# Convolution's partitions reordered from phase by channel to channel by phase: shuffle in and read back over 128 partitions in one transfer each, read back per channel tile

**Trace summary.** One profiled execution on the slowest core, in us unless ns is written; L12 is line 12 of the kernel. 1 busy time (PEld: TensorE's weight loads), 2 busy tenths in 40 slices (PEclk: granted clock), 3 DMA queues, 4 the chain that ended last, 5 costly groups with the idle time before them and its releaser, 6 DMA issues.

```text
span 1602.4 us, 23896 instructions; the slowest of 8 cores (1584.5 to 1602.4 us)
## 1 busy us (share of the span) xinstructions
PE 1479.8 (92%) x8572; PEld 724.3 (45%) x8572; DVE 752.6 (47%) x1266; ACT 446.2 (28%) x646; POOL 50.3 (3%) x106
## 2 busy tenths in 40 slices
PE   4889964899899999999998999999999999999995
PEld 1345563454343444444444445554344444444442
DVE  2443333466557453443556546545525261615356
ACT  3523343344210101111044544643010101010244
POOL 0000000000000000000000000000000000000000
PEclk9899985889999999999999999999999999999997
DMA  8357699901034021211202766552303040211013
GB/s 203 90 112 177 146 188 183 141 1 27 1 71 108 12 53 27 53 27 33 47 1 54 132 106 123 107 111 52 76 4 76 1 79 1 56 24 27 0 76 141
DMA packets 52222, 118.21 MB, mean 74 GB/s; under 512 B 6943, under 2 KB 34079, under 8 KB 44142
## 3 DMA queue, kind: packets, MB, share of 16 engines
q0 software_dynamic: 12672, 68.43, 23.9%
q1 hardware_dynamic: 39438, 48.27, 12.5%
HBM read 162.36 MB, written 24.44 MB: 117 GB/s over the span
## 4 chain that ended last, share of the span: by engine, by line
PE 79%; DMA 7%; DVE 5%; SPq 4%; issue 3%; ACT 3%; DVEq 0%; ACTq 0%; POOLq 0%
PE ps L372 64%; PE ps L399 5%; PE ps L549 4%; SPq L1519 3%; PE ps L384 2%; DMA csc<-STG 2%; DVE XT L1084 1%; PE ps L467 1%; DVE HT L973 1%; DMA CH<-csc 1%; DMA gsc<-GST 1%; DMA XT<-xt 1%; DMA RA<-w_pw 1%; PE ps L429 1%; ACT L740 1%
## 5 line engine op out<-in xcount | busy, mean ns | idle before, releaser
L372 PE MATMUL ps<-HT,RB 128*128 128x512 bf16 x3328 | 733.7, 381 | 4.4 <-DVE XT L1084 2.8
L372 PEld LDWEIGHTS ps<-HT,RB 128*128 128x128 bf16 x3328 | 323.2, 98 | 391.3 <-issue 12.9
L372 PE MATMUL ps<-HID,RB 128*128 128x512 bf16 (+1 forms) x1760 | 331.1, 344 | 19.5 <-DVE XT L1084 16.0
L1084 DVE TENSOR_TENSOR XT<-ps,XT 128x512 f32<-128x512 f32 (+1 forms) x480 | 267.6, 594 | 46.8 <-PE ps L372 46.5
L372 PEld LDWEIGHTS ps<-HID,RB 128*128 128x128 bf16 x1760 | 150.1, 98 | 197.4 <-issue 40.3
L1077 DVE TENSOR_TENSOR HID<-ps,SGB 128x512 bf16<-128x512 f32 (+1 forms) x110 | 64.1, 597 | 245.1 <-PE ps L372 222.0
L1077 DVE TENSOR_TENSOR HID<-ps,SG 128x512 bf16<-128x512 f32 (+1 forms) x110 | 64.0, 596 | 228.0 <-PE ps L372 198.8
L806 ACT ACTIVATE SGB<-ps 128x512 f32<-128x512 f32 (+1 forms) x110 | 57.1, 522 | 362.5 <-PE ps L372 361.4
L806 ACT ACTIVATE SG<-ps 128x512 f32<-128x512 f32 (+1 forms) x110 | 57.2, 522 | 354.2 <-PE ps L372 341.5
L399 PE MATMUL ps<-HT,RA 128*128 128x512 bf16 x512 | 122.8, 397 | 16.7 <-DMA RA<-w_pw 9.9
L732 ACT ACTIVATE HT<-XT 128x1024 bf16<-128x1024 f32 (+1 forms) x58 | 79.0, 1377 | 101.1 <-DVE XT L1084 48.1
(11 more groups left out here) (144 smaller groups left out, 867.1 us busy)
## 6 DMA issues: line engine op xcount, KB each, us to landing
RB<-w_in POOLq DMA_DIRECT2D x16, 1024.0 KB, 10.9
RB<-w_gate POOLq DMA_DIRECT2D x10, 1024.0 KB, 12.0
RB<-w_up POOLq DMA_DIRECT2D x10, 1024.0 KB, 7.6
RB<-w_down POOLq DMA_DIRECT2D x10, 1024.0 KB, 7.7
csc<-STG SPq DMA_DIRECT2D x16, 544.0 KB, 7.2
RB<-w_out POOLq DMA_DIRECT2D x8, 1024.0 KB, 13.1
y_p<-YF SPq DMA_DIRECT2D x8, 1024.0 KB, 3.9
XT<-xt SPq DMA_DIRECT2D x6, 1024.0 KB, 17.3
```

Source lines behind the costliest of these rows:

```text
L372: ins = pe.matmul(PS[b][:, :cols], w, x, start=(i == 0), stop=(i == len(pairs) - 1))
L1084: dve.tensor_tensor(out=xtile(t, m), in0=PS[banks.of[("dm", l, s, t, m)]][:, :w], in1=xtile(t, m), op=ALU.add).then_inc(*n.tick("xd", l, s ...
```

**Timings so far.**

| | us |
|---|---|
| median of 3 runs (lowest to highest) | 1606.98 (1604.29 to 1617.38) |
| the profiled execution: its time | 1604.47 |
| the profiled execution: span of the slowest core (core 6) | 1602.4 |
| TensorE busy in the span | 1479.8 (92%) |
| VectorE busy | 752.6 (47%) |
| ScalarE busy | 446.2 (28%) |
| SyncE's DMA queue: 39,438 packets, 48.27 MB | 12.5% of 16 engines' span |

**Task.**

```python
def _conv_mixer(h, ctx, w_pw1, b_pw1, w_dw, b_dw, ln_g, ln_b, w_pw2, b_pw2):
    a = h @ w_pw1 + b_pw1                                        # (B, L, 2D), D = 1024
    glu = a[..., :D_MODEL] * jax.nn.sigmoid(a[..., D_MODEL:])
    full = jnp.concatenate([ctx.astype(glu.dtype), glu], axis=1) # 30 rows of context, then L
    conv = lax.conv_general_dilated(full, w_dw[:, None, :], window_strides=(1,), padding='VALID',
        dimension_numbers=('NWC', 'WIO', 'NWC'), feature_group_count=D_MODEL) + b_dw   # width 31, per channel
    y = jax.nn.silu(_layernorm(conv, ln_g, ln_b))                # over the 1024 channels
    return y @ w_pw2 + b_pw2, full[:, -(CONV_WIDTH - 1):]
```

**Patch.** A partition of the convolution operands is now channel by phase (partition 8i+q, where it was 16q+i). Then a channel tile's shuffle into GA is one transfer over 128 partitions (it was eight over 16 each). The permutation of the output moves from the read back to the store: csc now holds channel x phase x position, the store writes runs of 1,088 B (272 fp32) where it wrote 4,352 B in one piece, and the read back of one channel tile and half is one transfer of 128 partitions with runs of 576 B (h=0) or 512 B (h=1). The read back is issued per channel tile: those of tiles 0 to 3 for h=0 go into the rounds of tiles 4 to 7, where they stood together behind the last round; for h=1 there are eight, where there were two groups of eight. The layer norm waits for the channel tiles that a step touches. The masks, the block matrix BLK and the selector SELF for the new order are made with a few instructions of VectorE in place of GpSimd's selects, and the tap values wv are half as large, since one int32 now holds the taps of two neighbouring phases in place of one tap doubled.

```diff
-CH_PARTS = {0: [(0, 4), (4, 5), (5, 6), (6, 7), (7, 8)], 1: [(0, 4), (4, 8)]}
...
-    wv_d = din("wv", [128, 8, 8 * NSH * NPH * 2])
+    wv_d = din("wv", [128, 8, 8 * NSH * NPH])
...
-    csc = nc.dram_tensor("csc", [8, 128, 8, UC], F32, kind="Internal").ap()
+    csc = nc.dram_tensor("csc", [8, 128, NPH, UC], F32, kind="Internal").ap()
...
-                i1 = WVI[c % NWV][:, 2 * k:2 * k + 2, :].rearrange("p g s -> p (g s)").unsqueeze(2)
+                shape = [128, 2 * NSH, 16, NPH // 2]
                 dve.tensor_tensor(out=WT[p % NW],
-                                  in0=MASK[:].unsqueeze(1).broadcast_to([128, 2 * NSH * NPH, 8]),
-                                  in1=i1.broadcast_to([128, 2 * NSH * NPH, 8]), op=ALU.bitwise_and).then_inc(*n.tick("wt", p))
+                                  in0=MASK[:].unsqueeze(1).unsqueeze(3).broadcast_to(shape),
+                                  in1=WVI[c % NWV][:, 2 * NSH * k:2 * NSH * (k + 1), :].unsqueeze(2).broadcast_to(shape),
+                                  op=ALU.bitwise_and).then_inc(*n.tick("wt", p))
...
-                for k, (a, b) in enumerate(CH_PARTS[0 if t == 4 else t // 2]):
-                    if a < c1 and b > c0:
-                        dve.wait_ge(*n.at(f"ch{0 if t == 4 else t // 2}_{k}"))
+                for c in range(c0, c1):
+                    dve.wait_ge(*n.at(f"ch{0 if t == 4 else t // 2}_{c}"))
...
         def shuffle_in(c):
-            v = gsc[c].rearrange("(b i) q u -> q i b u", b=8)
             if c >= 3:
                 sp.wait_ge(*n.at("cv", c - 3, 7))
             sp.wait_ge(*n.at(f"gso{c % 3}", c))
-            for q in range(NPH):
-                sp.dma_start(out=GA[c % 3][16 * q:16 * q + 16, :, 4:4 + UC], in_=v[q]).then_inc(*n.tickd(f"gsi{c % 3}", c, q))
-            n.mark((f"gsi{c % 3}", c), (f"gsi{c % 3}", c, NPH - 1))
+            sp.dma_start(out=GA[c % 3][:, :, 4:4 + UC], in_=gsc[c].rearrange("(b i) q u -> (i q) b u", b=8)) \
+                .then_inc(*n.tickd(f"gsi{c % 3}", c))
 
         def conv_out(c, part):
             sp.wait_ge(*n.at("cve", c, 4 * part + 3))
-            sp.dma_start(out=csc[c][:, 4 * part:4 * part + 4, :], in_=STG[c % NST][:, 4 * part:4 * part + 4, :]) \
+            sp.dma_start(out=csc[c].rearrange("(b i) q u -> (i q) b u", b=8)[:, 4 * part:4 * part + 4, :], in_=STG[c % NST][:, 4 * part:4 * part + 4, :]) \
                 .then_inc(*n.tickd(f"cvo{c % NST}", c, part))
...
-        def conv_in(h, k):
-
-            c0, c1 = CH_PARTS[h][k]
+        def conv_in(h, c):
+
             lo, w = (0, HCS) if h == 0 else (HCS, HC)
-            for c in range(c0, c1):
-                sp.wait_ge(*n.at(f"cvo{c % NST}", c))
-            v = csc[c0:c1].rearrange("c (q i) b u -> b i (c q) u", q=NPH)
-            for b in range(8):
-                sp.dma_start(out=CH[h][16 * b:16 * b + 16, c0:c1].rearrange("p c q u -> p (c q) u"),
-                             in_=v[b][:, :, lo:lo + w]).then_inc(*n.tickd(f"ch{h}_{k}", b))
-            n.mark((f"ch{h}_{k}",), (f"ch{h}_{k}", 7))
+            sp.wait_ge(*n.at(f"cvo{c % NST}", c))
+            sp.dma_start(out=CH[h][:, c], in_=csc[c][:, :, lo:lo + w]).then_inc(*n.tickd(f"ch{h}_{c}"))
...
@@ -1535,31 +1506,34 @@
             conv_out(c - 3, 0)
             shuffle_in(c)
             conv_out(c - 3, 1)
+
+            if c >= 4:
+                if c == 6:
+                    sp.wait_ge(*n.at("gso2", 5))
+                if c == 7:
+                    sp.wait_ge(*n.at("gso0", 6))
+                conv_in(0, c - 4)
+        conv_out(5, 0)
+        sp.wait_ge(*n.at("gso1", 7))
+        conv_in(0, 4)
+        conv_out(5, 1)
         sp.dma_start(out=ncp[:, :, :], in_=G32[:]).then_inc(*n.tickd("ncp"))
         sp.dma_start(out=ncn[:, :, :], in_=G32B[:]).then_inc(*n.tickd("ncn0"))
         n.mark(("ncn",), ("ncn0",))
-
-        sp.wait_ge(*n.at("gso2", 5))
-        sp.wait_ge(*n.at("gso0", 6))
-        conv_in(0, 0)
-        conv_out(5, 0)
-        conv_out(5, 1)
-        sp.wait_ge(*n.at("gso1", 7))
-        conv_in(0, 1)
         conv_out(6, 0)
+        conv_in(0, 5)
         conv_out(6, 1)
-        conv_in(0, 2)
         conv_out(7, 0)
+        sp.wait_ge(*n.at("cv", 5, 7))
+        conv_in(0, 6)
         conv_out(7, 1)
-        sp.wait_ge(*n.at("cv", 5, 7))
-        conv_in(0, 3)
         sp.wait_ge(*n.at("cv", 6, 7))
-        conv_in(0, 4)
+        conv_in(0, 7)
         sp.wait_ge(*n.at("cst", 7, 1))
         sp.wait_ge(*n.at("wt", 31))
         sp.wait_ge(*n.at("cv", 7, 7))
-        conv_in(1, 0)
-        conv_in(1, 1)
+        for c in range(8):
+            conv_in(1, c)
```

More of the change, by code:

```diff
@@ L216, in build @@
     BLK = sb("BLK", [128, 128], BF16)
-    MASK = sb("MASK", [128, 8], I32)
+    MASK = sb("MASK", [128, 16], I32)
     EPST = sb("EPST", [128, 2], F32)
@@ L233, in build @@
     WTB = [at(f"WTB{i}", [128, 2, NSH, 128], BF16, O_W + 2560 * i) for i in range(NW)]
-    WT = [w[:].rearrange("p g s n -> p (g s n)").bitcast(I32).rearrange("p (s w) -> p s w", w=8) for w in WTB]
+    WT = [w[:].rearrange("p g s n -> p (g s n)").bitcast(I32).rearrange("p (a i w) -> p a i w", i=16, w=NPH // 2) for w in WTB]
     G32 = at("G32", [128, 8, 32], F32, O_W + 14656)
@@ L242, in build @@
     CCQ = at("CCQ", [128, 8, UC], BF16, O_CC + 4352)
-    WVB = [at(f"WVB{i}", [128, 8 * NSH * NPH * 2], BF16, O_CC + 8704 + 1280 * i) for i in range(NWV)]
-    WVI = [w[:].bitcast(I32).rearrange("p (g s) -> p g s", g=8) for w in WVB]
+    WVB = [at(f"WVB{i}", [128, 8 * NSH * NPH], BF16, O_CC + 8704 + 640 * i) for i in range(NWV)]
+    WVI = [w[:].bitcast(I32).rearrange("p (a w) -> p a w", w=NPH // 2) for w in WVB]
     GAH = [at(f"GAH{i}", [128, 8, 4, 16], BF16, O_CC + 12544 + 1024 * i) for i in range(3)]
@@ L252, in build @@
     IDENT = at("IDENT", [128, 128], F32, O_CC + 512)
[L253 to L260, removed]
+    IDQ = at("IDQ", [128, NPH], F32, O_CC + 1024)
+    IDI = at("IDI", [128, 16], F32, O_CC + 1056)
+    IDN = at("IDN", [128, 16], F32, O_CC + 1120)
     RB = [at(f"RB{i}", [128, 4096], BF16, 8192 * i) for i in range(NRING)]
@@ L1139, in vector @@
         dve.wait_ge(*n.at("ident"))
[L1140 to L1151, removed]
+        dve.tensor_reduce(out=IDQ[:], in_=IDENT[:].rearrange("p (i q) -> p q i", q=NPH), axis=AX.X,
+                          op=ALU.add).then_inc(*n.tick("idq"))
+        dve.tensor_reduce(out=IDI[:], in_=IDENT[:].rearrange("p (i q) -> p i q", q=NPH), axis=AX.X,
+                          op=ALU.add).then_inc(*n.tick("idi"))
+        dve.wait_ge(*n.at("idq"))
+        dve.tensor_scalar(out=SELF[:], in0=IDQ[:], scalar1=1.0 / 16.0, scalar2=None, op0=ALU.mult).then_inc(*n.tick("self"))
+        dve.tensor_scalar(out=BLK[:].rearrange("p (i q) -> p i q", q=NPH),
+                          in0=IDQ[:].unsqueeze(1).broadcast_to([128, 16, NPH]), scalar1=1.0 / 1024.0, scalar2=None,
+                          op0=ALU.mult).then_inc(*n.tick("consts"))
+        dve.wait_ge(*n.at("idi"))
+        dve.tensor_scalar(out=IDN[:], in0=IDI[:], scalar1=-1.0, scalar2=None, op0=ALU.mult).then_inc(*n.tick("idn"))
+        dve.wait_ge(*n.at("idn"))
+        dve.tensor_copy(out=MASK[:], in_=IDN[:]).then_inc(*n.tick("mask"))
         dve.wait_ge(*n.at("vec"))
@@ L1415, in gpsimd @@
         pool.memset(ONESF[:], 1.0).then_inc(*n.tick("onesf"))
-        pool.memset(SCALEF[:], 1.0 / 1024.0).then_inc(*n.tick("scalef"))
-        pool.wait_ge(*n.at("scalef"))
+        pool.wait_ge(*n.at("onesf"))
         pool.affine_select(out=IDENT[:], in_=ONESF[:], pattern=[[1, 128]], compare_op=ALU.is_equal, fill=0.0, base=0,
                            channel_multiplier=-1).then_inc(*n.tick("ident"))
[L1420 to L1434, removed]
         for b in range(3):
@@ L1620, in _prep_shared @@
     w16 = np.asarray(inp["conv_w_dw"][0], f).T.reshape(NG, 16, KW).transpose(1, 0, 2)
-    wv = np.zeros((NPH, 16, NG, NSH, NPH, 2), f)
+    wv = np.zeros((16, NPH, NG, NSH, NPH), f)
     for p in range(NPH):
@@ L1626, in _prep_shared @@
                 if 0 <= lag < KW:
-                    wv[p, :, :, s, q, :] = w16[:, :, KW - 1 - lag, None]
-    wv = np.ascontiguousarray(wv.reshape(128, 8, 8 * NSH * NPH * 2))
+                    wv[:, p, :, s, q] = w16[:, :, KW - 1 - lag]
+    wv = np.ascontiguousarray(wv.reshape(128, 8, 8 * NSH * NPH))
     def by_columns(w, widths):
@@ L1638, in ph @@
     def ph(v):
-        return np.tile(np.asarray(v, f).reshape(NG, 16).T, (NPH, 1))
+        return np.repeat(np.asarray(v, f).reshape(NG, 16).T, NPH, axis=0)
     cols2 = [ph(inp["conv_b_dw"][0])]
@@ L1682 @@
         sh[:, 2:] = st.reshape(16, 30, 8, 8, 16)
-        m["sch"] = np.ascontiguousarray(sh.reshape(16, 4, NPH, 8, 8, 16).transpose(2, 5, 3, 4, 1, 0).reshape(128, 8, 512))
+        m["sch"] = np.ascontiguousarray(sh.reshape(16, 4, NPH, 8, 8, 16).transpose(5, 2, 3, 4, 1, 0).reshape(128, 8, 512))
         in_maps.append(m)
```

**Forecast.** Around the change TensorE stops being the bound: DMA is saturated from 220 to 280 us and queue order counts. 12 + 6 + 3 less about 1 takes 1607 to 1587, the clock perhaps 1 more: 1586 us, range 1570 to 1602.

**Outcome.** The edit saved 1.5% of the run time.

The changed kernel takes 1579.05 us (median; 1575.65 to 1580.77). Its ratio to the kernel before is 0.9854, with a 95% interval of 0.9815 to 0.9892: 1.46% faster, or 1607 x 0.0146 = 23.5 us. (The two medians as such lie 27.9 us apart; the runs of the kernel before spread from 1604.29 to 1617.38 us. The text goes by the ratio, which compares fast runs alone: some runs of a kernel are slower by several per cent, at a lower granted clock.) The forecast was 1586 us.

The account below looks back on a forecast made before the run.

Parts of the forecast that it names:

- a staging buffer that comes free earlier: Last convolution: with three of four early reads moved ahead, its staging buffer comes free about 12 us earlier.
- a shorter last store: End of the first half's stores: the last store lands in about 7 us instead of 13.12, counted as 6 us.
- finer waits of the layer norm: Second half: the layer norm can start on each pair of tiles, worth about 3 us.
- less 1: Stores into csc: about 1 us of extra store cost stays on the path.
- the view that a packet costs the same in either form: Read backs: both layouts read 16,384 runs of 576 and 512 B; a packet took 76 ns, engines being the limit.
- The clock gave more than 1 us: TensorE's granted clock: a steadier clock may give 1 us more.
- The way to a loss that was named: Five convolution rounds: store packets and early reads collide with weight loads, 5 us stall each, 1612 us; over 1% slower 0.08.

**Why the forecast held, and which of its steps did not.**

The forecast was 1586 us with a range of 1570 to 1602; the kernel took 1579.05, a ratio to before of 0.9854 (0.9815 to 0.9892), 23.5 us less. The forecast's sum was 12 us for a staging buffer that comes free earlier, 6 for a shorter last store, 3 for finer waits of the layer norm, less 1. Its first term was right in size. Its second had the wrong sign, and the view that a packet costs the same in either form was wrong and hid the largest cause. Two errors worked against each other, so that the total came so near is in part luck.

**Main cause: the read back got cheaper by its form.** The forecast took 76 ns for a packet, from a stretch that mixes all kinds, and held that number for both layouts because the runs (576 and 512 B) and their count did not change. Taken only where the second half's 512 B runs stream, SyncE's queue shows this in the kernel before (270 to 290 us), in that kernel with each transfer landing in every eighth partition instead of in 16 neighbours (270 to 290 us), and in the changed kernel (257 to 269 us):

```profile
q1 hardware_dynamic: 4260, 2.11, 126.4%
```

```profile
q1 hardware_dynamic: 6617, 3.28, 122.9%
```

```profile
q1 hardware_dynamic: 6087, 3.11, 99.8%
```

That is stretch x 16 x share / packets: 320 x 1.264 / 4,260 = 95 ns, 320 x 1.229 / 6,617 = 59 ns, and 192 x 0.998 / 6,087 = 31 ns for the same 512 B, at 105, 164 and 259 GB/s. The slow thing was a transfer of 256 KB that lands in 16 neighbouring partitions, and not the packet. With the new form alone and the reads left in their old place the kernel took 1583.57 us, ratio 0.9896 (0.9847 to 0.9946), the larger part of the gain. With the old form alone put into the new order it took 1588.94 us, ratio 0.9938 (0.9916 to 0.9960). With nothing but the landing partitions of the old kernel's reads spread it took 1590.55 us, ratio 0.9923 (0.9905 to 0.9942). At the first gate product of the FFN, by the median of the eight cores, the whole change brings 17.9 us, the new form alone 16.5, the old form in the new order 11.9 and the spread landing alone 9.3: the two halves of the change overlap and do not add up. The form holds the shuffle into GA too, which no run changed alone; but with the shuffle kept in its new form and only the read backs cut into eight transfers each, 2.4 to 3.5 us of the 17.9 are left.

The 95 ns are not what such a packet costs by itself. In the old kernel with its reads issued one channel tile at a time, in transfers of 64 KB over the same 16 neighbours, the queue's 5,744 packets took 65.6% of the engines from 270 to 290 us, 37 ns each, at 131 GB/s. The likely difference is waiting inside the recorded time of a packet when several large transfers are in flight; that is argued and not shown.

The Trainium skill, SBUF - State Buffer, section on the DMA port swizzle, maps partitions 0 to 15 to 4 of 16 ports and gives 104 GB/s for them at 1 MiB; the trace of the slowest core agrees, with 104 to 109 GB/s; on the other seven cores the same reads moved 109 to 128 GB/s from 270 to 290 us, somewhat more. By its formula every eighth partition reaches 8 ports, for which it gives 189 to 196 GB/s on contiguous partitions; the run here measured 158 to 167, in the right direction and lower.

What stays open is the rest of the way, from 59 to 31 ns. Between the spread old read and the new one three things differ at once: 16 or 128 partitions in a transfer, a scattered or a contiguous source in HBM, and 16 transfers of 256 KB or 8 of 512 KB. No run parted them.

**Where it counted.** Before, the layer norm of column tile 2 stood 10.82 us in VectorE's queue for the second half's data, ahead of work that TensorE needed; VectorE's timeline before:

```profile
271.06 1.22 DVE L1047 TENSOR_TENSOR CH<-CH,ps 128x1024 f32<-128x1024 f32 x1 [17.00 <-DMA CH<-csc]
...
315.89 2.35 DVE L1047 TENSOR_TENSOR CH<-CH,ps 128x1024 f32<-128x1024 f32 x2 [10.82 <-DMA CH<-csc]
```

and after, where the wait at the second half is gone:

```profile
259.22 1.22 DVE L1041 TENSOR_TENSOR CH<-CH,ps 128x1024 f32<-128x1024 f32 x1 [16.82 <-DMA CH<-csc]
...
290.11 4.61 DVE L1041 TENSOR_TENSOR CH<-CH,ps 128x1024 f32<-128x1024 f32 x4 [1.12 <-PE ps L439]
```

From the first pw2 product to the statistics of the first FFN, TensorE needs 36.8 us instead of 44.6, 7.8 less. The forecast had 3 for this, as an effect of finer waits; it was that the reads were over. TensorE's timeline before shows how: 4.36 us idle, and then the same 16 products in 6.05 us that take 3.61 at the full clock.

```profile
319.05 6.05 PE L467 MATMUL ps<-HT,RP 128*128 128x512 bf16 x16 [4.36 <-DVE XT L1064]
```

This belongs to the slowest core. On the other seven cores of the kernel before VectorE waited at most 5.7 us for the second half, and TensorE needed 36.1 to 37.1 us for the same stretch, as all cores do after (36.1 to 37.6). By the median of all eight cores the change brings 15.4 us at the first pw2 product, still 15.4 at the statistics of the FFN, and 17.9 at its first gate product.

**The staging buffer, predicted right.** The store that frees the buffer of the last convolution no longer queues behind four tiles' reads, and the mean is spread at 235.21 us instead of 248.43: 13.2 us, 12 forecast. By the median of the eight cores it is 16.0 (247.6 and 231.6). Both halves of the change do this: the order alone brought it to 236.65 us, the form alone to 242.96.

**The last store, predicted wrong.** It was to land in about 7 us instead of 13.12; it took 17.19, and before that the queue held it back, which the forecast had not counted. First, the queue. Its data were ready at 232.09 us, when ScalarE had written the last part of STG (230.49 + 1.60), but it was issued at 236.78:

```profile
230.49 1.60 ACT L754 ACTIVATE STG<-ps,VEC 128x272 f32<-128x272 f32 x4
```

```profile
228.30 1.46 SPq L1483 DMA_DIRECT2D csc<-STG  x2
236.16 0.52 SPq L1492 DMA_DIRECT2D CH<-csc  x1
236.78 10.36 SPq L1483 DMA_DIRECT2D csc<-STG  x1
```

In the new order the read of tile 6 stands ahead of the last store, and that read waits until the store of tile 6 has landed, at 236.09 us. That is 4.7 us in which a ready store stood behind a wait; on the other seven cores it was 2.7 to 7.2 us. Before, the last store was issued 0.07 us after its data were ready (245.33 and 245.40 us). No run moved the last store alone. But with the reads and stores in the old order and the new form it stood ahead of that read and was issued 0.07 us after its data were ready; and the lead of 7.8 us that the changed kernel has over that one at the spread (235.21 against 242.96) has shrunk to 2.7 where the last store has landed (253.97 against 256.62). That is much of why the new order adds so little to the new form.

Second, it landed in 17.19 us. GpSimd's queue issues 2 MB of FFN weights when the last convolution ends, which was on the page and not in the sum. After the change they stand 5.4 to 6.0 us ahead of the store:

```profile
230.83 0.53 POOL L1442 DMA_DIRECT2D RB<-w_gate  x1 [21.27 <-PE ps L427]
231.35 0.54 POOL L1444 DMA_DIRECT2D RB<-w_up  x1
```

With these two loads held back until the first half had been read, the last store took 6.31 us and the first gate product came 7.2 us earlier (1573.81 us, ratio 0.9818, 0.9793 to 0.9842). The store's fourfold number of packets is not the cause: in the kernel before with only the landing of its reads spread, where the last store has the old runs of 4,352 B and was issued 2.7 and 2.2 us behind the same loads, it took 19.13 us. Before the change the loads were issued at 244.76 and 245.28 us, 0.6 and 0.1 us ahead of the store, so they may have had a part in its 13.12 us too; no run held them back there. The Trainium skill, DMA: Bandwidth & Descriptors, section "Issuing engines are not separate DMA queues", says that transfers from all issuing engines run on the same 16 DMA engines and interleave; the run with the loads held back agrees, with 6.31 against 17.19 us.

So of the 13.2 us at the spread 8.6 were left where the last store was issued (245.40 and 236.78 us) and 258.52 - 253.97 = 4.6 where it landed. They grew again to 11.8 at the first pw2 product because the last read of the first half was there 5.2 us after the store had landed instead of 12.5 (253.97 to 259.22 and 258.52 to 271.06 us). Either half of the change alone shortens that wait (5.4 us with the form alone, 6.0 with the old form in the new order), so the cheaper read is not its only cause; what else is stays open.

**The clock gave more than 1 us.** Between the FFN's first statistics and its first gate product TensorE does the same work in 24.2 us instead of 28.2. Before, it had idled behind the late reads, and the granted clock from 330 to 350 us was 0.83 with TensorE busy throughout; after, it was 1.00 from 320 to 350 us. The same block of 64 pw2 products took 15.79 us and then 13.98. On the cores of the kernel before the stretch took 24.2 us twice and 27.4 to 30.7 us six times; after the change it took 24.2 on all eight. On five of those six TensorE had no such idle stretch, only gaps of 1.4 us and less behind the FFN's first statistics, and gaps of that size stand in the changed kernel too; how much of the lower clock there goes back to the late reads stays open.

The three pieces, 11.8 + 7.8 + 4.0, make the 23.6 us between the two profiled spans, those of the slowest cores.

**The way to a loss that was named** (store packets and early reads stalling the convolution rounds) did not happen: in the stretch from 160 to 180 us the DMA share went from 0.62 to 0.77 and TensorE stayed full, 19.98 us of 20.

**What to carry to other kernels.**

Before one holds the cost of a packet fixed, one takes it from the very stretch in which that kind of transfer streams: packets of the same 512 B were recorded at 95, 59 and 31 ns here, depending on how the transfers lay over the partitions. Here a layout in which a read back spans all 128 partitions was worth more than its placing in time (ratio 0.9896 against 0.9938), and it also made fine pieces affordable, since each issue of a small transfer cost 0.47 to 0.67 us. And when a stage ends earlier, look at what else its end triggers: here 2 MB of weights moved ahead of the store on the path. When reads are put between stores on one queue, one looks for a wait that a store on the path then stands behind: here the last store stood 4.7 us behind the wait of a read.

**What the runs showed of the hardware that I had not expected.**

- The DMA share is not work done. In the kernel before, the engines were at 1.27 and moved 107 GB/s (270 to 290 us); after, at 0.98 (260 to 280 us) and 1.00 (257 to 269 us), they moved 240 and 261 GB/s.
- Transfers of 64 KB with runs of 512 B came no faster than one in 0.47 us (old layout) or 0.67 us (new layout, cut in eight) from SyncE's queue, with the DMA engines at 0.66 and 0.48. At that size neighbours or every eighth partition made no difference: 1596.17 and 1596.05 us.
- In the old layout transfers of 64 KB to successive groups of 16 neighbours together moved 131 GB/s, more than the 105 GB/s of those of 256 KB.
